# Input projections between the key tiles, and the gates' sigmoids between the copies of gathered rows, in a decoder block on eight cores

### Which function is being tuned?

```python
xn = rms_norm(h, norm1_g)
b, c, u, q, k, v, g_conv, g_attn = split(xn @ w_in)          # eight sections, 1024 columns each
y_conv = (b * causal_dwconv3(c * u)) @ w_out_conv
y_attn = rms_norm(diff_attention(rope(q), rope(k), v)) @ w_out_attn   # p1 - lam * p2, causal
h = h + (sigmoid(g_conv) * y_conv + sigmoid(g_attn) * y_attn) @ w_o
# PEER: 8 heads, each picks 16 of 128 x 128 experts from two lists of 128 keys
h = h + sum(gelu(rms_norm(h) . u_tab[expert]) * gate * v_tab[expert])
out = rms_norm(h, final_norm_g)
```

### What was edited?

The order of work on TensorE becomes: key tiles 0 to 3, all of c, u and b, tile 4, q and gc, tiles 5 to 7, half of ga, the scores, the other half of ga; `mix_conv(0)` now comes ahead of `turn_prob(2)`. The order of the loads, the splits and the rotations follows, and some PSUM banks change. The values go to bank 7 in place of bank 2, so that they need no longer wait for the gates to be read from bank 2. The sigmoids of the gates, and the loads of activation tables that go with them, stand between the first four copies to pxT in place of ahead of all eight.

```diff
+VALUE_BANK = 7
-LOADS = chunks("k", [0, 1, 2]) + [(n, i) for i in range(3) for n in "cu"]
-LOADS += chunks("k", [3]) + [("c", 3), ("u", 3)] + chunks("b") + chunks("q") + chunks("gc") + chunks("ga")
+LOADS = chunks("k", [0, 1]) + [(n, i) for i in range(CHUNKS) for n in "cu"] + chunks("b") + chunks("k", [2])
+LOADS += chunks("q") + chunks("gc") + chunks("k", [3]) + chunks("ga")
-KEY_TILE_BANKS = (0, 1, 2, 3, 5, 1, 2, 3)
+KEY_TILE_BANKS = (0, 1, 2, 3, 5, 1, 0, 4)
-HALO_BANK = 0
+HALO_BANK = 5
...
             # ScalarE
-            split_hi(4)
-            split_hi(5)
             rotate(0)
...
-            rotate(4)
-            rotate(5)
-            split_hi(6)
-            split_hi(7)
             act.wait_ge(w_used, sec_done("u"))
...
-            rotate(6)
+            split_hi(4)
             act.wait_ge(w_used, sec_done("b"))
             copy(b_sb[:], bank[:, 6]).then_inc(b_out, 1)
-            rotate(7)
+            split_hi(5)
+            rotate(4)
+            split_hi(6)
...
             copy(own_queries(0), turned_queries(0)).then_inc(qT_ready, 1)
+            split_hi(7)
+            rotate(5)
+            rotate(6)
+            rotate(7)
...
             for c in range(DC):
                 act.wait_ge(px_mm, c + 1)
                 copy(pxT[:, c]...)
+                if c == 0:
+                    act.wait_ge(w_used, sec_done("gc"))
+                    act.activation(sgc[:], bank[:, 3], ACT.Sigmoid).then_inc(gates_out, 1)
+                if c == 1:
+                    act.wait_ge(w_used, sec_done("ga"))
+                if c in (1, 2):
+                    gates_of(c - 1)
+                if c == 3:
+                    act.activation(warm[:, 0:1], eps[:], ACT.Sqrt)
...
             # VectorE
-            split_lo(4)
-            split_lo(5)
             dve.wait_ge(own_turned, 1)
...
             convolve()
-            rotate(6)
+            split_lo(4)
             dve.wait_ge(bT_mm, 1)
...
-            rotate(7)
+            split_lo(5)
+            rotate(4)
             rotate_queries()
+            split_lo(6)
...
+            split_lo(7)
+            dve.wait_ge(q_ready, 2)
+            rotate(5)
+            rotate(6)
+            rotate(7)
...
             # TensorE
             keys(3, row_factors)
-            keys(4)
             pe.wait_ge(own_ready, 3)
             for part in range(CHUNKS):
                 project_part("c", part, 4, own_x)
                 project_part("u", part, 6, own_x)
-                if part == 0:
-                    pe.wait_ge(k_ready, 1)
                 project_halo(part)
-                if part == 1:
-                    keys(5)
-            keys(6)
             pe.wait_ge(cu_ready, 1)
             turn(4, cu)
...
             project("b", 6, own_x)
-            keys(7)
+            pe.wait_ge(cuT_out, 2)
+            keys(4)
...
-            pe.wait_ge(k_ready, KT)
-            gate_parts("gc", 3, range(0, 2))
+            pe.wait_ge(k_ready, 4)
+            gate_parts("gc", 3, range(CHUNKS))
             pe.wait_ge(q_ready, 2)
             pe.wait_ge(bz_ready, 1)
             turn(7, q_sb).then_inc(qT_mm, 1)
-            gate_parts("gc", 3, range(2, 3))
-            pe.wait_ge(cuT_out, 2)
+            keys(5)
+            keys(6)
+            keys(7)
+            gate_parts("ga", 2, range(0, 2))
             scores(0)
             scores(1)
-            gate_parts("gc", 3, range(3, 4))
-            gate_parts("ga", 2, range(0, 1))
+            gate_parts("ga", 2, range(2, 4))
             turn_prob(0)
             scores(2)
-            gate_parts("ga", 2, range(1, 2))
             scores(3)
             turn_prob(1)
-            gate_parts("ga", 2, range(2, 3))
+            pe.wait_ge(max_ready, 5)
+            mix_conv(0)
             turn_prob(2)
-            gate_parts("ga", 2, range(3, 4))
-            pe.wait_ge(max_ready, 5)
-            mix_conv(0)
             turn_prob(3)
             mix_conv(1)
```

More of the change, by code:

```diff
@@ L493, in _ @@
                     sp.dma_start(const_sb[:], consts).then_inc(const_in, 16)
-                if (name, part) == ("k", 2):
+                if (name, part) == ("c", 0):
                     sp.dma_start(rope_sb[0:HD // 2], rope_k).then_inc(rope_in, 16)
@@ L558, in _ @@
             pool.wait_ge(mask_made, 2)
-            pool.wait_ge(k_ready, KT)
+            pool.wait_ge(k_ready, KT - 1)
             pool.memset(mask_odd[:, 0:T - P], 0.0).then_inc(mask_made, 1)
@@ L702, in _, with gates_of @@
             pT_split(PAIRS - 1)
[L703 to L706, removed]
+            def gates_of(k):
                 for g in range(QUARTERS):
@@ L710, in _ @@
                         .then_inc(gates_out, 1)
-            act.activation(warm[:, 0:1], eps[:], ACT.Sqrt)
             for c in range(DC):
@@ L725, in _ @@
                     act.wait_ge(o_sq, j)
-                act.activation(junk_a[:, 0:P], turned(2)[:, j], ACT.Square, accum_out=stat[:, j:j + 1]).then_inc(o_sq, 1)
+                act.activation(junk_a[:, 0:P], turned(VALUE_BANK)[:, j], ACT.Square, accum_out=stat[:, j:j + 1]).then_inc(o_sq, 1)
             act.wait_ge(o_sq, J)
@@ L902, in rotate_queries @@
                 dve.wait_ge(w_used, sec_done("q"))
-                dve.wait_ge(k_ready, KT)
+                dve.wait_ge(k_ready, 5)
                 by_pair = "p (n r d) -> p n r d"
@@ L968, in _ @@
                                        ALU.mult, ALU.subtract).then_inc(x_lo_done, 1)
[L969 to L972, removed]
             dve.wait_ge(w_used, sec_done("u"))
@@ L1011, in _ @@
             for j in range(J):
-                v.tensor_scalar(o_n[:, j], turned(2)[:, j], rs_o[:, j:j + 1], None, ALU.mult).then_inc(o_ready, 1)
+                v.tensor_scalar(o_n[:, j], turned(VALUE_BANK)[:, j], rs_o[:, j:j + 1], None, ALU.mult).then_inc(o_ready, 1)
             dve.wait_ge(gates_out, 1 + SETS * QUARTERS)
@@ L1307, in keys @@
                 pe.wait_ge(kw_lo_done, t - 1)
-                if t >= 5:
-                    pe.wait_ge(k_ready, {5: 2, 6: 3, 7: 4}[t])
+                if t in (5, 6):
+                    pe.wait_ge(k_ready, {5: 2, 6: 1}[t])
                 b = KEY_TILE_BANKS[t]
@@ L1363, in _ @@
             pe.wait_ge(halo_ready, 2)
-            pe.wait_ge(k_ready, 5)
             turn(5, cu_halo).then_inc(cuT_mm, 1)
@@ L1386, in _, with mix_conv @@
             turn(7, q_sb).then_inc(qT_mm, 1)
-            gate_parts("gc", 3, range(2, 3))
-            pe.wait_ge(cuT_out, 2)
+            keys(5)
+            keys(6)
+            keys(7)
+            gate_parts("ga", 2, range(0, 2))
             scores(0)
             scores(1)
-            gate_parts("gc", 3, range(3, 4))
-            gate_parts("ga", 2, range(0, 1))
+            def mix_conv(part):
+                project_part("co", part, 4, lambda c: bzT[:, c % J * 2 + c // J])
+            gate_parts("ga", 2, range(2, 4))
             turn_prob(0)
             scores(2)
-            gate_parts("ga", 2, range(1, 2))
             scores(3)
             turn_prob(1)
-            gate_parts("ga", 2, range(2, 3))
+            pe.wait_ge(max_ready, 5)
+            mix_conv(0)
             turn_prob(2)
-            gate_parts("ga", 2, range(3, 4))
-            pe.wait_ge(max_ready, 5)
-            def mix_conv(part):
-                project_part("co", part, 4, lambda c: bzT[:, c % J * 2 + c // J])
-            mix_conv(0)
             turn_prob(3)
@@ L1431, in values @@
                     for half in range(2):
-                        last = pe.matmul(turned(2)[half * OWN:(half + 1) * OWN, j],
+                        last = pe.matmul(turned(VALUE_BANK)[half * OWN:(half + 1) * OWN, j],
                                          pxT[:, c, head_cols(half * J + j)], w[:, c % 2, half, j],
@@ L1441, in _ @@
                 rows_under(c)
-                if c == 1:
-                    pe.wait_ge(gates_out, 2)
                 if c:
@@ L1451, in _ @@
             pe.wait_ge(o_ready, J)
+            pe.wait_ge(gates_out, 1)
             turn(3, o_n[:].rearrange("p j n -> p (j n)")).then_inc(oT_mm, 1)
```

### What does the profiler show before the change?

How to read it: one execution, slowest core, us unless ns; L and a number is a source line. 1 busy time by engine, 2 the same in 40 slices (tenths; PEclk the granted TensorE clock), 3 DMA queues, 4 the chain that set the end, 5 groups by cost and what they waited for, 6 DMA issues and landing times.

```text
span 400.8 us, 5010 instructions; the slowest of 8 cores (394.8 to 400.8 us)
## 1 busy us (share of the span) xinstructions
PE 268.3 (67%) x1956; PEld 139.0 (35%) x1956; DVE 195.1 (49%) x510; ACT 98.8 (25%) x192; POOL 91.9 (23%) x104
## 2 busy tenths in 40 slices
PE   7999999999999899877788623242532333213445
PEld 3878443546333687433344301111210111001211
DVE  1556854251346000514636099999944444443544
ACT  3595824142033723100112311111000000000302
POOL 6350000000000000001551218181864542220000
PEclk9998989898899999995596958555655565566555
DMA  7999585999999999998899999999999999999992
GB/s 232 311 341 340 179 266 166 334 294 301 297 326 340 337 335 343 343 341 280 254 319 342 341 339 333 342 347 339 324 331 344 340 331 347 331 341 341 336 309 111
DMA packets 19231, 124.70 MB, mean 311 GB/s; under 512 B 2532, under 2 KB 2916, under 8 KB 4872
## 3 DMA queue, kind: packets, MB, share of 16 engines
q0 software_dynamic: 9504, 67.11, 49.6%
q1 hardware_dynamic: 8984, 56.22, 42.5%
q10 hardware_dynamic: 720, 1.05, 0.9%
HBM read 124.12 MB, written 0.26 MB: 310 GB/s over the span
## 4 chain that ended last, share of the span: by engine, by line
PE 46%; DMA 27%; DVE 15%; issue 6%; ACT 4%; POOL 1%; POOLq 0%; DVEq 0%; SPq 0%; ACTq 0%
PE bank L1217 12%; DMA uv_first<-in_experts,last_rows 10%; DMA uv_first<-in_experts,expert 10%; DVE junk_d L1146 8%; PE bank L1457 7%; DMA home<-in_weights 6%; PE bank L1238 4%; PE bank L1239 4%; PE bank L1240 4%; PE bank L1233 2%; PE bank L1432 2%; PE bank L1346 1%; PE bank L1331 1%; POOL uv_first L510 1%; PE bank L1533 1%
## 5 line engine op out<-in xcount | busy, mean ns | idle before, releaser
L510 POOL DMA_INDIRECT ring<-in_experts,expert x26 | 29.9, 1152 | 112.2 <-DVE expert L1102 86.7
L1457 PE MATMUL bank<-ring,spread 128*32 128x256 f32 x208 | 24.6, 627 | 44.6 <-DVE spread L1157 44.6
L1217 PE MATMUL bank<-ring,xT_own 128*64 128x512 f32 x192 | 48.1, 649 | 0.0
L1146 DVE CUSTOM_DVE_ANT_0 junk_d<-ring,xd 128x1024 bf16<-128x1024 f32 x26 | 31.8, 1224 | 24.1 <-DMA ring<-in_experts,expert 22.6
L779 ACT ACTIVATE hid<-dots,rs 128x4 f32<-128x4 f32 (+2 forms) x20 | 5.9, 296 | 128.2 <-DVE dots L1146 128.2
L1457 PE MATMUL bank<-home,spread 128*32 128x256 f32 x96 | 11.4, 633 | 28.0 <-DVE spread L1157 28.0
L1457 PEld LDWEIGHTS bank<-ring,spread 128*32 128x32 f32 x208 | 8.7, 166 | 58.1 <-DVE spread L1157 49.9
L591 ACT ACTIVATE k_rot<-bank 32x512 f32<-32x512 f32 x32 | 18.8, 588 | 21.6 <-PE bank L1240 16.2
L1217 PEld LDWEIGHTS bank<-ring,xT_own 128*64 128x64 f32 x192 | 13.6, 145 | 28.2 <-issue 28.2
L1146 DVE CUSTOM_DVE_ANT_0 junk_d<-home,xd 128x1024 bf16<-128x1024 f32 x12 | 14.7, 1225 | 13.9 <-DMA home<-in_experts,expert 13.6
L510 POOL DMA_INDIRECT home<-in_experts,expert x12 | 14.0, 1169 | 32.4 <-PE bank L1457 29.9
(11 more groups left out here) (256 smaller groups left out, 553.1 us busy)
## 6 DMA issues: line engine op xcount, KB each, us to landing
ring<-in_weights SPq DMA_DIRECT2D x40, 1024.0 KB, 13.9
late<-in_weights SPq DMA_DIRECT2D x4, 1024.0 KB, 27.5
home<-in_weights SPq DMA_DIRECT2D x4, 1024.0 KB, 25.8
uv_home<-in_weights SPq DMA_DIRECT2D x2, 1024.0 KB, 17.4
x_sb<-in_x_rest SPq DMA_DIRECT2D x3, 512.0 KB, 8.7
ring<-in_k_first ACTq DMA_DIRECT2D x4, 256.0 KB, 9.4
ring<-in_k_next SPq DMA_DIRECT2D x2, 512.0 KB, 12.8
x_sb<-in_x_first SPq DMA_DIRECT2D x2, 256.0 KB, 3.9
```

The lines of the kernel that those rows point to most:

```text
L510: pool.indirect_dma_start(out=dst, out_offset=None, in_=table, in_offset=bass.IndirectOffsetOnAxis(ap=rows, axis=0)).then_inc(landed, 16)
L1146: v.tensor_tensor_reduce(junk_d[:], uv_slot(s)[:, 0:D], xd[:, set_of(s)], 1.0, 0.0, ALU.mult, ALU.add, accum_out=dots[:, s:s + 1]).then_in ...
L1217: last = pe.matmul(bank[half * OWN:(half + 1) * OWN, b], lhs(2 * part + c), w[:, c, half], start=fresh and part == 0 and c == 0, stop=part ...
L1457: last = pe.matmul(bank[at_quarter(g), b, 0:QW], lhs, w[:, g * QW:(g + 1) * QW], start=start, stop=stop)
```

### What were the times without the change?

| | before |
|---|---|
| median of 3 executions | 399.56 us (399.55 to 399.81) |
| the profiled execution: its time, its span on the slowest core | 402.8 us, 400.8 us |
| TensorE busy | 268.3 us (67%) |
| VectorE, ScalarE, GpSimd busy | 195.1, 98.8, 91.9 us |
| DMA moved | 124.70 MB, mean 311 GB/s |
| DMA busy share, 20 to 40 / 40 to 60 / 60 to 80 / 80 to 100 us | 1.00 / 0.68 / 0.77 / 0.94 |
| DMA busy share, 120 to 180 / 180 to 200 / 220 to 400 us | 1.00 / 0.83 / 0.95 |
| TensorE busy, 40 to 120 / 120 to 140 / 160 to 180 us | 80.0 of 80 / 18.2 of 20 / 15.8 of 20 us |
| granted TensorE clock, 40 to 100 us | 0.87 to 0.88 |

### What was predicted before the run?

TensorE was taken to bound the kernel from 40 us to the attention stage, late weights from about 155 us. Gain 5.6 us against loss 6.2 us gave +0.6 us, 400.1 us, with a range of 396.8 to 402.4 us.

### What happened to the run time?

The kernel now needs 1.5% more time.

The changed kernel took 405.90 us (median of 4 executions, 404.68 to 406.98) against 399.60 us before: 1.0153 times the time before, with a 95% interval of 1.0134 to 1.0173, or 6.1 us more (the medians are 6.3 us apart). The prediction was 400.1 us, in a range of 396.8 to 402.4 us. The profiled executions are 402.8 us before and 404.68 us after.

The account below looks back on a forecast made before the run.

Parts of the forecast that it names:

- 5.6 us of TensorE's waits: TensorE before the first routing: 3.8 us of waits for home chunks and 1.8 us for a pxT copy go.
- 6.2 us of new ones: TensorE waits opened after the u projection (about 2.2 us), before scores(0) (about 1 us) and in the softmax (about 3 us).
- Behind the u projection: TensorE waits for the c copy, the product and the halo copies, formerly hidden by key tiles: about 2.2 us.
- before the scores: Scores(0) waits for the last key tile's rotation, under only two gate parts of 1.86 us each: about 1 us.
- in the softmax: Three projection parts, 5.6 us, no longer stand inside the 14.2 us softmax chain: gaps of about 3 us.
- The 3.8 us wait for home chunks: Late weights from about 155 us; emptying the ring sooner wins 6 to 7 us of DMA time, enough to remove 3.8 us.
- the DMA's idle time between 40 and 100 us: DMA queues partly idle behind a full ring lose some 12 us; 6 to 7 us of this is won.
- the 1.8 us for pxT: TensorE waits for a pxT copy behind ScalarE's sigmoids, placed from about 155 us; spreading the sigmoids removes 1.8 us.
- What moves the routing moves the end: Gathers issue after the first routing and fill the DMA queues to the end, so the end moves equally: +0.6 us.

### Why was the prediction wrong: the waits were foreseen, the clock behind them was not?

The prediction said that the change removes 5.6 us of TensorE's waits, opens 6.2 us of new ones, and so moves the first routing, and the end with it, by 0.6 us, to 400.1 us. The kernel took 405.9 us against 399.6.

**The new waits were sized nearly right.** Behind the u projection 2.2 us were forecast and 2.7 measured on the slowest core, before the scores 1 and 0.9, in the softmax 3 and 3.6: 6.2 against 7.2 us. The operations kept their lengths; the key tiles and gate parts that had covered them were gone.

**The step that failed: a wait was priced at its length alone.** Behind the new waits TensorE's granted clock drops to 0.50, 1.2 GHz, while the engine works at full load again. In the first trace of the changed kernel the slowest core waits 1.5 and 1.2 us behind u, and then shows 0.50 from 66 to 72 us; b takes 9.23 us instead of 7.42. After softmax waits of 1.1, 0.5 and 1.9 us, the eight matmuls of `mix_conv(1)` take 3.56 us instead of 1.87. Over three traces of the changed kernel, each on another chip, b was slowed on 16 of 24 cores and `mix_conv(1)` on 14 of 24.

These drops are the main cause of the loss. This was shown on two other chips than that of the result. With unused matmuls in the gaps, which leave the order of all real work as it is, b took 7.09 us on all sixteen cores of two traces. On the second of these chips that kernel took 394.8 us, where the changed kernel took 399.4 us (a single time) and the kernel before 395.8 us: the drops cost about 4.6 us, more than the whole loss, and without them the change is a gain of 0.24% (interval 0.07 to 0.41%). On another chip, filling the gaps behind u alone gave 3.0 us; those in the softmax alone gave 1.5 us, which is not clear of the noise of three times each. The Trainium skill, page "TensorE: Matmul & The Clock Gate", section "What's actually happening", says that a gate halves TensorE's clock according to how busy the engine has been recently. By that rule filled gaps keep full pace, and the traces agree: 7.09 us against up to 9.65.

**A drop hits some cores and not others, and the time is that of the slowest.** The waits are nearly the same on all eight cores, and which cores are slowed differs between traces: b took 9.41, 9.41 and 7.09 us on core 2, and 7.09, 7.09 and 8.78 us on core 4. In the first trace the mean of the eight cores lost 1.1 us on b (8.37 us against 7.30 before) and 0.5 us on `mix_conv(1)`. Core 1, which lost on both, ended last.

**The gain was read from the one slowest core, and came out by luck.** The 3.8 us wait for home chunks was that of core 3. The eight cores waited 0, 0, 0.7, 3.8, 2.6, 1.8, 3.4 and 3.0 us, 1.9 us on the mean. That the wait would go was right: the DMA's idle time between 40 and 100 us fell from 12.2 to 6.0 us by the shares (0.81, 0.95 and 0.94 after), the home chunks landed 12.4 us after issue instead of 25.8, and the wait went on every core. So did the 1.8 us for pxT (it stood at 135.7 us, ahead of the first `values`, and not behind 155 us as the prediction has it, which changes nothing in the sum). From the first `values` to the first routing the cores took 46.3 us before and 42.9 after, 3.5 us less with rounding, more than the 1.9 of the waits. Half-clock stretches behind the old waits went too: on four cores before, the stretch behind the pxT wait took 1.3 to 1.6 us longer, and on core 3 the clock was at 0.50 from 182 to 192 us, behind the wait for home chunks. So the gain was 1.8 + 3.5 = 5.3 us on the mean, near the 5.6 forecast, but 1.6 us of it was no wait. The old waits were priced too low by the same step as the new ones.

**The two halves.** On one chip the sigmoids' half alone changed nothing (0.9995): the 1.8 us wait went, and TensorE waited 5.5 us on the mean for weights. The projections' half alone brought all new waits and 2.8 us of loss. So the order of projections makes the loss. That the sigmoids' part can pay only where weights come early is argued, not shown.

**What moves the routing moves the end: right.** From the first routing to the end the cores took 215.1 us before and 214.8 us after, and the mean span rose by 2.8 us where the routing rose by 3.1.

**The sum, from the first traces, on the mean of the cores:** up to the first `values`, 6.8 us of new waits (the wait before the scores was shorter on most cores), 1.6 us of clock, less 1.8 us for pxT, make 6.6 us, where 6.5 were measured; 3.5 us come back before the routing, which leaves about 3 us.

**What stays open.** Of the 6.1 us measured, these two traces account for about 3, and the gaps were not filled on that chip. The profiled execution of the kernel before was 3.2 us longer than its timed ones, so it was no typical one. The same change lost 3.6 us (a single time) on a second chip and 0.37% (0.00 to 0.73%) on a third. On the chip of the 6.1 us the granted clock was 0.85 to 0.92 between 20 and 60 us on every core in both kernels, on the three others that were used 1.00. On one of these the weights were waited for longer with the old order (5.5 us with the sigmoids' half alone), so the new order may have more to win there. That this explains the different losses was only argued.

**Where the softmax is covered again the loss is gone.** With two gc parts held back and the ga parts spread over the softmax, the softmax waits vanished, `mix_conv(1)` took 1.94 us on the four cores read, and the kernel was level with the one before (0.9992, interval 0.9972 to 1.0011). This is so although some waits for home chunks of 0.5 to 2.1 us came back and b, behind its unchanged waits, still took 9.41 to 9.54 us on three of the four cores.

### What carries over to other kernels?

Price a new wait of TensorE with the half-clock stretch that may follow it, not by its length alone, and look at the granted clock behind every present wait: where it falls, that wait is worth more than it shows. Read waits on all cores before taking one out of the sum, since the slowest core can show the longest, as here (3.8 us against 1.9 us on the mean). When independent work is moved forward to free a ring, ask which chain of dependent steps it had been covering.

### What was not expected of the hardware?

None of the waits ahead of the slowed matmuls was longer than 1.9 us, and yet the clock fell to its lower level: behind waits of 1.5 and 1.2 us, with 0.6 us of work between them, b took up to 9.65 us instead of 7.09. It did so on 16 of 24 cores with the same program. A single wait of 1.8 us, for pxT in the kernel before, was followed by 0.50 on core 0 and by 1.00 on core 3. Matmuls whose result nobody reads made the kernel 4.6 us faster (394.8 us, against a single time of 399.4).
